# Decode loop: the compressed key products of the next sequence placed in front of the selected values of this one

**Trace summary.** How to read it: one execution, slowest core, us unless ns; L and a number is a source line. 1 busy time by engine, 2 the same in 40 slices (tenths; PEclk the granted TensorE clock), 3 DMA queues, 4 the chain that set the end, 5 groups by cost and what they waited for, 6 DMA issues and landing times. The chain is left out here.

```text
span 1114.2 us, 22583 instructions
## 1 busy us (share of the span) xinstructions
PE 1074.0 (96%) x8368; PEld 764.9 (69%) x8368; DVE 624.3 (56%) x1623; ACT 362.3 (33%) x893; POOL 86.7 (8%) x184
## 2 busy tenths in 40 slices
PE   6899999999999999998999999999999999999997
PEld 3455599998886687777766766665545477667675
DVE  0645323463423467758767776743334488888884
ACT  0422001121112466545545564641112133333331
POOL 0210100110000011101001000011000110000000
PEclk9999999999999989999999999999999999999999
DMA  9933260011006230000000000005685367888882
GB/s 351 311 116 95 79 203 2 16 37 54 1 1 123 56 104 2 1 1 1 2 1 2 2 1 2 1 1 120 146 306 175 104 215 266 274 270 273 281 227 93
DMA packets 96612, 120.25 MB, mean 108 GB/s; under 512 B 31569, under 2 KB 65380, under 8 KB 95480
## 3 DMA queue, kind: packets, MB, share of 16 engines
q1 hardware_dynamic: 96504, 118.81, 34.7%
HBM read 104.41 MB, written 14.36 MB: 107 GB/s over the span
## 5 line engine op out<-in xcount | busy, mean ns | idle before, releaser
L549 PE MATMUL PS<-AR 128*128 128x256 f32 (+2 forms) x896 | 219.7, 403 | 0.0
L549 PEld LDWEIGHTS PS<-AR 128*128 128x128 f32 x896 | 167.8, 190 | 45.2 <-issue 6.2
L1747 PE MATMUL PS<-CA,AR 128*128 128x128 f32 x704 | 112.5, 284 | 2.1 <-ACT AR L1821 1.9
L2084 PE MATMUL PS<-AR 128*128 128x512 f32 x256 | 112.3, 592 | 0.0
L963 DVE TENSOR_TENSOR AR<-PS,AR 128x256 f32<-128x256 f32 (+2 forms) x80 | 36.2, 452 | 131.5 <-PE PS L549 131.4
L1747 PEld LDWEIGHTS PS<-CA,AR 128*128 128x128 f32 x704 | 77.7, 143 | 46.1 <-issue 29.6
L1821 ACT ACTIVATE AR<-PS 128x512 f32<-128x512 f32 (+1 forms) x108 | 58.2, 546 | 132.5 <-PE PS L1747 131.6
L1725 PE MATMUL PS<-AR 128*128 128x65 f32 (+1 forms) x688 | 91.1, 274 | 0.5 <-DVE AR L1974 0.5
L1725 PEld LDWEIGHTS PS<-AR 128*128 128x128 f32 x688 | 86.4, 196 | 0.8 <-issue 0.8
L2084 PEld LDWEIGHTS PS<-AR 128*128 128x128 f32 x256 | 47.5, 190 | 54.0 <-issue 54.0
L1806 ACT ACTIVATE AR<-PS,SM_ 128x512 f32<-128x512 f32 (+4 forms) x192 | 76.6, 471 | 17.1 <-DVE SM_ L1908 10.1
(11 more groups left out here) (364 smaller groups left out, 1615.0 us busy)
## 6 DMA issues: line engine op xcount, KB each, us to landing
AR<-in_cache_nsa SPq DMA_DIRECT2D x128, 256.0 KB, 4.7
AR<-in_cache_mla SPq DMA_DIRECT2D x128, 96.0 KB, 3.7
AR<-in_x_prompt SPq DMA_DIRECT2D x16, 512.0 KB, 4.6
AR<-in_w_ada SPq DMA_DIRECT2D x3, 2048.0 KB, 11.8
AR<-in_w_in SPq DMA_DIRECT2D x6, 1024.0 KB, 8.3
AR<-in_w_ada SPq DMA_DIRECT2D x8, 512.0 KB, 4.4
AR<-in_w_out SPq DMA_DIRECT2D x4, 1024.0 KB, 10.1
AR<-in_w_out SPq DMA_DIRECT2D x2, 2048.0 KB, 17.7
```

Of the source, the lines that this page charges most:

```text
L549: mm = pe.matmul(bank[:, 0:WIDE[g]], tokens[:, k, :], w, start=(fresh and k == 0), stop=(last and k == 3), skip_group_check=True)
L1747: mm = pe.transpose(PS[:, 4 + c % 2, P * (t - t0):P * (t - t0) + P], tile(u, t), ident)
L2084: mm = pe.matmul(PS[0:n, 2 + 2 * (m % 2) + c, :], YTO[m % 2][:, f, 0:n], weights[:, f, 512 * c:512 * c + 512], start=(f == 0), stop=(f == 7))
```

**Old kernel.**

- median of 3 runs: 1117.08 us (1113.02 to 1117.72)
- profiled execution: its own time: 1116.27 us
- profiled execution: span: 1114.2 us, granted clock 0.991
- TensorE busy: 1074.0 us, 96%
- VectorE busy: 624.3 us, 56%
- ScalarE busy: 362.3 us, 33%
- DMA moved: 120.25 MB

**Computes.**

```
def compress(k, w, pe):                        # blocks of 32 tokens, stride 16
    ch = k[:, :n_chunks * CMP_STRIDE].reshape(B, n_chunks, CMP_STRIDE, G_A, HD_A)
    blk = concatenate([ch[:, :-1], ch[:, 1:]], axis=2) + pe
    return einsum('bnlgd,lde->bnge', blk, w)

kc, vc = compress(full[:, :, 0], w_ck, pe_k), compress(full[:, :, 1], w_cv, pe_v)
p_c   = masked_softmax(q . kc * scale + bias);   o_cmp = p_c . vc
idx   = top_k(importance of the blocks from p_c, 16)
o_sel = masked_softmax(q . ks[idx] * scale + bias_s) . vs[idx]
o_win = masked_softmax(q . k_win * scale + bias) . v_win
o_lat = softmax(q_lat . ckv + q_rope . k_rope) . ckv
y     = x + gate * ([gates . (o_cmp, o_sel, o_win) * silu(z_a) | o_lat w_uv * silu(z_b)] @ w_out)
```

**Change tried.** In the loop, `key_products` of sequence b + 1 is called at the end of sequence b, ahead of `selected_values(b)`; before, it stood at the head of sequence b + 1, behind `ahead("V3")` of sequence b. For the first sequence it stays at the head. Nothing else is edited.

```diff
             for b in range(NB):
                 ahead = (lambda name: chunk(pe, b + 1, name)) if b + 1 < NB else (lambda name: None)
-                key_products(b)
                 if b == 0:
+                    key_products(b)
                     wait_read(pe, 0, "V2")
                 window_scores(b)
                 compressed_scores(b)
...
                     keep_warm(pe, 5, (512, 256))
+                if b + 1 < NB:
+                    key_products(b + 1)
                 selected_values(b)
                 ahead("V3")
```

**Outcome.** About level: a run takes 0.46% more time than it did.

| | before | after |
|---|---|---|
| median | 1116.41 us (10 runs, 1111.73 to 1119.18) | 1119.6 us (10 runs, 1118.12 to 1126.23) |
| ratio | 1 | 1.0046 (95% interval 1.0027 to 1.0064) |
| span of the profiled execution | 1114.2 us | 1117.4 us |

The change makes the kernel slower by 0.46%, with the interval clear of none: 5.1 us of 1116.4, 3.0 to 7.1 by the interval. (The ratio is formed from all runs; the two medians by themselves lie 3.2 us apart.) TensorE's stall went away where it was meant to, a nearly equal one appeared at the key products, and a larger one where the forecast put it.

What follows compares the result with a forecast made beforehand. The prediction took the decode loop as bound by TensorE, with one short loan to VectorE. Seven turns at 0.65 us gave 4.6 us on the median of 1117.08 us: 1121.7 us, range 1117.5 to 1124.5.

Steps and rivals of the forecast that it cites:

- rival B: Key products: four semaphores or a later K3 copy add 0.2 us; turn costs 0.85 to 1.0 us, 1123.6 us; chance 0.15.
- Start of the key products: Key products wait for ScalarE's K3 copy, ending at 993.33, and load at 993.45, between 993.38 and 993.53.
- Key products in front of the selected values: Key products take 1.09 us, so selected values load at 994.54, not 993.73: stall gone, but 0.81 us late.
- The rule of the Trainium skill: Weight loads pulled ahead between key products and selected values: bubble gone, turn about 0.45 us, sum 3.2 us.
- V3's copy late: VectorE's copy of V3 starts at 996.44, not 995.63: 0.81 us late, waiting 1.27 us instead of 0.46.
- TensorE's own arrival: Window scores follow V3's transposes at 996.3, 0.3 us earlier; no wait at latent scores; L2586 ends near 1002.7.
- The release of L2606: Probabilities wait for VectorE's L2846, ending at 1003.54, and load at 1003.59 or 1003.60 instead of 1002.94: 0.65 us later.
- no slack at all: Upper bound at L2606: latency 0.21 us; with key products at 993.53, 0.89 us per turn and 6.2 us in all.
- Nothing won back behind L2606: Everything from L2606 to the next K3 copy moves with it, so each turn costs 0.65 us and recovers none.
- Rivals A and C: At L2606, A: delay absorbed, a gain, 1115.0 us, chance 0.07; C: no difference, VectorE-bound part catches up, 1117.1 us, 0.08.

Runs made afterwards that it cites:

- e_hoist2: The changed kernel with two semaphores (copies of ScalarE and VectorE) instead of four in front of the key products: steady period 27.15 us, seven turns +4.80 us, one run.
- e_dvefirst: The changed kernel with VectorE's three latent turns put ahead of its copy of V3: period 26.22 us, ratio 0.9964; timed again, 26.46 us and 0.9987.
- e_dve_hoist: The changed kernel with VectorE's latent turns ahead of its V3 copy and one semaphore in front of the key products: period 25.92 us, ratio 0.9964.
- e_v3mid: The changed kernel with V3's transposes moved ahead of the selected values, behind the key products: period 26.45 us, ratio 1.0002.

**Why the prediction was right, and where its sizes were off.**

The forecast was 1121.7 us (range 1117.5 to 1124.5), 4.6 us more than before, by a wait that leaves L2647 and returns larger at L2606. The mechanism came as described; two terms of the sum were mis-sized, one of them outside its stated bounds. The range was wide enough to take in most of rival B, so that it was met says little about the size. And one of the forecast's own signs of being wrong, "a period of 27.3 us or more with a longer wait at the key products (B)", is what the trace shows: 27.38 us, and 3.0 us of waiting there.

1. *Start of the key products: mis-sized, and outside its bounds.* K3's copy does come last. But 0.12 us was taken from its end to the load, with 0.20 as the most; it is 0.33. The bound of another 0.05 us for each further semaphore held roughly for the second (0.11, e_hoist2) and not for the next two, which cost 0.22 together. This is 0.21 us per turn, the larger part of the miss. It is also what rival B described: its place, its cause (the four semaphores), its 0.2 us and its turn of 0.85 to 1.0 us. The turn measured 0.92. B had been given 0.15. It also means that the stall was not filled: TensorE waits 0.43 us per turn (3.0 / 7) for K3's copy, in place of the 0.46 at L2647.
2. *Key products in front of the selected values:* 1.09 us forecast, 994.32 - 993.22 = 1.10 measured. The rule of the Trainium skill (TensorE: Matmul & The Clock Gate, "Step-by-step: what each phase is for"), by which weights could be pulled ahead there, would have saved a bubble; the trace after shows the bubble of 0.20 us in front of L2647, as at the other changes of shape of this turn. So the rows were the better guide.
3. *V3's copy late:* the steps of 1.21 and 0.69 us are 1.21 and 0.70. Measured from the last L2606 the copy was at 995.63 - 976.47 = 19.16 us and is at 996.23 - 976.03 = 20.20: 1.04 us late, not 0.81, by the error of step 1. VectorE's wait is 1.50 us, not 1.27.
4. *TensorE's own arrival:* earlier, as forecast, and of no use, as it said. From V3's load to that of the window scores it is 995.92 - 995.53 = 0.39 us, not about 0.55: both have the 128x128 shape, and the bubble of a change of shape is missing. The forecast priced no shape change saved, and took the stall of 3.2 us for all that the change could win; e_dvefirst and e_dve_hoist win this 0.2 us per turn besides.
5. *The release of L2606: mis-sized.* 0.05 us of latency were taken; L2848 ends at 1003.28 and the load is at 1003.40, 0.12 us. So VectorE's slack before was 0.09 us and not 0.16. That is 0.07 us per turn, within the bound that had been kept for no slack at all. Steps 1 and 5 together: 0.65 + 0.21 + 0.07 = 0.93 us per turn. The turn shown grew by 0.90 (27.37 against 26.47), as V3's copy itself took 0.03 us less; the mean is 0.92, since in one turn the key products' load came 0.42 us behind K3's copy and not 0.33.
6. *Nothing won back behind L2606:* right. From L2606 to the end of the next K3 copy it was 993.33 - 976.47 = 16.86 us and is 992.89 - 976.03 = 16.86.

The trace thus says 6.4 us for the seven turns, above the 4.1 to 6.2 that were stated as bounds of the sum; the timing says 5.1 us, with an interval of 3.0 to 7.1 that holds the forecast and the trace's figure alike, and 6.3 us between runs of equal clock. Rivals A and C fell with the profile after: L2606 waits for VectorE seven times, and the loop is longer.

**What to carry to other kernels.**

Before filling a stall of one engine with later work, look at what the work is moved past and who is fed by that: here 1.1 us of TensorE's time moved in front of a transpose that VectorE waits for, and VectorE had 0.1 us of room. If the fed engine's list is fixed, give it something independent to do in the gap in the same edit; that alone turned +6.4 us into -1.6, or into -0.3 in an execution that waited for its pages. Check too whether the stall is filled or only moves to the work that was put in front of it, and count the changes of tile shape: here the gain came from one change fewer. And an instruction that will really wait should carry one semaphore: move those that are satisfied early onto an instruction ahead of it.

**What the runs showed of the hardware.**

- From the end of the releasing instruction to the waiting weight load: 0.05 us with one semaphore, 0.11 with two, 0.33 with four, when the late one is waited for first. The further ones are wait instructions of 51 ns each on TensorE's own list (trace of after, L2529 and L2531).
- A weight load of another tile shape than the one before came after a bubble of 0.17 to 0.20 us at every change at this turn; between V3's transposes and the window scores, both 128x128, there was none. One change fewer made the turn about 0.2 us shorter (e_dvefirst against e_v3mid).
- After an idle time of 1.2 us at the start of the attention, with TensorE busy without a gap before it, the granted clock fell from 1.00 to 0.50 in four of twelve profiled executions and did not in eight; those four reached the decode loop some 3 us later. That is as much as the differences measured here, and the reason to read a change of this size from the period in the trace as well as from the median, and to compare runs of equal mean clock: those with 0.994 lie within 1.5 us in before and 0.7 us in after.
